# Three weight buffers and written-out passes in a two-layer mixture-of-experts kernel

**Trace summary.** The page is one execution under the profiler, slowest core; times in us unless marked ns, Lnnn a source line. Parts: engine busy times, 40 slices in busy tenths (PEclk is TensorE's granted clock), DMA queues, the critical chain, the costliest instruction groups (busy, mean ns, idle before and its releaser), DMA issues. The chain is left out here.

```text
span 1557.8 us, 18601 instructions
## 1 busy us (share of the span) xinstructions
PE 1285.5 (83%) x6770; PEld 746.9 (48%) x6770; DVE 449.3 (29%) x1204; ACT 382.9 (25%) x1006; POOL 183.2 (12%) x226
## 2 busy tenths in 40 slices
PE   3899999999987929887877958999998397887883
PEld 1377777776774513232322326878764132332232
DVE  0444445534542141111010144233333211010014
ACT  1244443544342111111111132222223011010011
POOL 0021101111110021111111001111100311111100
PEclk9999999999998969999998989999999598898896
DMA  9554233433022266999999872343204499999973
GB/s 380 228 235 179 112 123 124 180 130 156 21 112 111 85 279 263 405 414 398 404 417 403 358 305 96 102 135 107 74 4 202 176 381 398 410 414 394 409 319 128
DMA packets 50226, 372.90 MB, mean 239 GB/s; under 512 B 8460, under 2 KB 24180, under 8 KB 29940
## 3 DMA queue, kind: packets, MB, share of 16 engines
q1 hardware_dynamic: 43700, 359.47, 58.1%
q0 software_dynamic: 6464, 12.61, 2.5%
HBM read 362.49 MB, written 16.90 MB: 244 GB/s over the span
## 5 line engine op out<-in xcount | busy, mean ns | idle before, releaser
L1947 PE MATMUL bank<-slot,scr 128*64 128x512 f32 x608 | 308.1, 666 | 91.6 <-DMA slot<-in_w_u 89.6
L1949 PE MATMUL bank<-slot,scr 128*64 128x512 f32 x608 | 308.1, 666 | 0.0
L1947 PEld LDWEIGHTS bank<-slot,scr 128*64 128x64 f32 x608 | 89.1, 152 | 282.7 <-issue 183.7
L2049 DVE TENSOR_TENSOR scr<-scr,bank 64x512 f32<-64x512 f32 x38 | 26.2, 690 | 417.8 <-ACT scr L2014 417.8
L1966 PE MATMUL bank<-slot,scr 128*64 128x512 f32 x304 | 138.4, 598 | 1.0 <-DVE scr L2054 1.0
L1968 PE MATMUL bank<-slot,scr 128*64 128x512 f32 x304 | 138.5, 598 | 0.0
L663 PE MATMUL bank<-hnP,slot 128*128 128x387 f32 x384 | 131.6, 489 | 1.3 <-issue 1.3
L2014 ACT ACTIVATE scr<-bank 64x512 f32<-64x512 f32 x38 | 22.4, 590 | 382.0 <-PE bank L1949 382.0
L663 PEld LDWEIGHTS bank<-hnP,slot 128*128 128x128 f32 x384 | 70.0, 190 | 44.1 <-issue 1.8
L1341 PE MATMUL bank<-yT,slot 128*128 128x384 f32 x256 | 86.8, 500 | 5.0 <-DMA slot<-in_w_out 3.7
L1949 PEld LDWEIGHTS bank<-slot,scr 128*64 128x64 f32 x608 | 89.1, 152 | 0.0
(11 more groups left out here) (309 smaller groups left out, 1877.3 us busy)
## 6 DMA issues: line engine op xcount, KB each, us to landing
slot<-in_w_g SPq DMA_DIRECT2D x38, 2048.0 KB, 17.5
slot<-in_w_u SPq DMA_DIRECT2D x38, 2048.0 KB, 22.9
slot<-in_w_d SPq DMA_DIRECT2D x38, 2048.0 KB, 24.4
slot<-in_ada_w SPq DMA_DIRECT2D x24, 2048.0 KB, 13.1
slot<-in_gdn_w SPq DMA_DIRECT2D x8, 2048.0 KB, 9.8
slot<-in_mlstm_w SPq DMA_DIRECT2D x8, 2048.0 KB, 8.3
slot<-in_w_out SPq DMA_DIRECT2D x2, 4096.0 KB, 14.5
slot<-out_d SPq DMA_DIRECT2D x6, 1024.0 KB, 7.0
```

Source lines behind the costliest of these rows:

```text
L1947: gate = nc.tensor.matmul(bank[0:CAP, 0, :], x, w_gate[par][:, k, :], start=(k == 0), stop=(k == KD - 1))
L1949: up = nc.tensor.matmul(bank[CAP:2 * CAP, 1, :], x, w_up[par][:, k, :], start=(k == 0), stop=(k == KD - 1))
L2049: nc.vector.tensor_tensor(hid[0:CAP, :], sl[CAP:2 * CAP, :], bank[CAP:2 * CAP, 1, :], ALU.mult).then_inc(e["hid"], 1)
```

**Starting point.**

| | us |
|---|---|
| median of 3 runs | 1559.58 |
| lowest, highest | 1559.54, 1565.46 |
| the profiled execution: its own time | 1559.58 |
| the profiled execution: span from first to last instruction | 1557.8 |
| TensorE busy | 1285.5 (83% of the span) |
| VectorE / ScalarE / GpSimd busy | 449.3 / 382.9 / 183.2 |
| moved by DMA | 372.90 MB, mean 239 GB/s |

**Task.**

```python
D_MODEL, N_EXPERTS, N_GROUPS, TOP_K, D_FF = 1024, 16, 4, 2, 512     # SEQ 128 + DEC_SEQ 256 tokens

def _moe(h, router_w, router_bias, w_gate, w_up, w_down):
    x = h.reshape(B * T, D)
    probs = softmax(x @ router_w)
    sel = (probs + router_bias).reshape(-1, N_GROUPS, EXP_PER_GROUP)
    grp = argmax(sum(top_k(sel, TOP_K)[0], -1))
    _, local = top_k(take_along_axis(sel, grp), TOP_K)
    expert = grp * EXP_PER_GROUP + local
    w = take_along_axis(probs, expert); w = w / sum(w)
    gates = sum(one_hot(expert, N_EXPERTS) * w, axis=1)
    hid = silu(einsum('nd,edf->nef', x, w_gate)) * einsum('nd,edf->nef', x, w_up)
    return einsum('nef,efd->nd', hid * gates, w_down)

# per layer: x = x + g1 * mixer(norm(x));  x = x + g2 * moe(norm(x))
```

**Modification.** A third set of expert weight slots is laid over the tiles of normed activations and a part of the scratch, all of which now lie in one tensor with the slots. Pass p uses set p mod 3 for the first 16 passes, which are written out with constant experts; the further passes run in a loop with two sets, and there are at least two of them. Gate and up weights of the first expert are requested during the mixer, in layer 1 its down weights too; the rest of the first three experts after the mixer's output projection, interleaved with the stores of the normed tokens. After that each weight is requested when its set comes free. The layer 1 output projection's weights go to other slots and are requested after the first rows and states of its heads. Two output tiles alternate, so that an eviction waits for the scatter before the last one. Some semaphores of the mLSTM are replaced by others that it shares with the DeltaNet.

```diff
-        slot = sb("slot", [P, 6, SLOT])
+        SCR = 10752
+        PAD = T + 3
+        big = sb("big", [P, 6 * SLOT + KD * (PAD + 2 * T) + SCR])
+        slot = big[:, 0:6 * SLOT].rearrange("p (s n) -> p s n", s=6)
+        w_exp = big[:, 0:BUFS * 3 * SLOT].rearrange("p (b w n) -> p b w n", b=BUFS, w=3)
...
                 else:
                     wout_sync(sp, 0)
+                    gate_up_in(sp, 0, 0, 0)
...
-        WOUT_AT = (2, 0)
+        WOUT_AT = (2, 3)
...
-            sp.wait_ge(delta_mm, 2 * KD)
-            wout_sync(sp, 1)
             sp.wait_ge(gate_dve, G0 + 2)
...
             rows_and_states(1)
+            sp.wait_ge(cols_mm, 2)
+            wout_sync(sp, 1)
+            sp.wait_ge(delta_mm, 2 * KD)
+            gate_up_in(sp, 1, E, 0)
...
+                elif h + 1 < H:
+                    sp.wait_ge(m_vz_ps, NT * (h + 1))
+                    down_in(sp, 1, E, 0)
...
-        ysb = take(D)
+        ysb = take(2 * D).rearrange("p (s n) -> p s n", s=2)
...
             turn_tokens(0, 0)
-            gate_up(0, 0)
-            turn_tokens(1, 1)
-            turn_hidden(0, True)
-            with pe.Fori(1, n - 1, 2) as p:
-                gate_up(p, 1)
-                turn_tokens(p + 1, 0)
-                down(p - 1, 0)
-                turn_hidden(p)
-                gate_up(p + 1, 0)
-                turn_tokens(p + 2, 1)
-                outputs_taken(p - 1)
-                down(p, 1)
-                turn_hidden(p + 1)
-                outputs_taken(p)
...
+            for p in range(E):
+                gate_up(p, p % BUFS, loaded(layer, p))
+                turn_tokens(p + 1, (p + 1) % 2)
+                if p > 1:
+                    outputs_taken(p - 2)
+                if p > 0:
+                    down(p - 1, (p - 1) % BUFS, loaded(layer, p - 1))
+                turn_hidden(p, p == 0)
+
+            with pe.Fori(0, more, 2) as i:
+                gate_up(i + E, EVEN, i // 2 + 6)
+                turn_tokens(i + (E + 1), 1)
+                outputs_taken(i + (E - 2))
+                down(i + (E - 1), ODD, i // 2 + 6)
+                turn_hidden(i + E)
...
+            for p in range(E - 2):
+                pool.wait_ge(e["xp"], p + 3)
+                gather(p + 4, p % 2, 2 * p + 5)
+                scatter(p, p % 2, 2 * p + 6)
+                if p > 0:
+                    landed(p - 1, (p - 1) % 2)
...
+        def moe_first_sync(sp, layer):
+
+            x = layer * E
+            sp.wait_ge(delta_mm, KD * (2 * layer + 1))
+            if layer == 0:
+                down_in(sp, layer, x, 0)
+            gate_up_in(sp, layer, x + 1, 1)
+            down_in(sp, layer, x + 1, 1)
+            gate_up_in(sp, layer, x + 2, 2, ("w_g",))
+            route_sync(sp, layer)
+            sp.wait_ge(e_tr, 3 * layer + 3)
+            gate_up_in(sp, layer, x + 2, 2, ("w_u",))
+            sp.wait_ge(e_hn_out, 16 * NT * (layer + 1))
+            down_in(sp, layer, x + 2, 2)
+
+        def moe_sync(sp, layer, more):
             e = moe[layer]
+            for p in range(BUFS, E):
+                sp.wait_ge(e["up"], 2 * (p - 2))
+                gate_up_in(sp, layer, layer * E + p, p % BUFS)
+                if p > BUFS:
+                    sp.wait_ge(e["y_ps"], 2 * (p - 3))
+                    down_in(sp, layer, layer * E + p - 1, (p - 1) % BUFS)
...
+            with sp.Fori(0, more, 2) as i:
+                x = [expert(i + j) for j in range(3)]
+                wait_turn(sp, e["up"], i * 2 + 2 * (E - 1), e_place, 3 * layer + 3)
+                gate_up_in(sp, layer, x[1], EVEN)
+                wait_turn(sp, e["y_ps"], i * 2 + 2 * (E - 2), e_place, 3 * layer + 3)
+                down_in(sp, layer, x[0], ODD)
+                wait_turn(sp, e["up"], i * 2 + 2 * E, e_place, 3 * layer + 3)
+                gate_up_in(sp, layer, x[2], ODD)
+                wait_turn(sp, e["y_ps"], i * 2 + 2 * (E - 1), e_place, 3 * layer + 3)
+                down_in(sp, layer, x[1], EVEN)
```

More of the change, by code:

```diff
@@ L46 @@
 N_PASSES = E + MAX_MORE
+BUFS = 3
 FAR = 1 << 20
@@ L1933, in used, with gu_in, d_in, loaded @@
             return bank[:, b, :].rearrange("p (k c) -> p k c", c=P)[:, :, 0:CAP]
-        def moe_pe(pe, layer, n):
+        EVEN, ODD = 1, 0
+        def gu_in(layer, buf):
+            return gu_in2 if buf == 2 else moe[layer][f"gu_in{buf}"]
+        def d_in(layer, buf):
+            return d_in2 if buf == 2 else moe[layer][f"d_in{buf}"]
+        def loaded(layer, p):
+            before = layer * (E // BUFS) if p % BUFS == 2 else 0
+            return before + p // BUFS + 1
+        def moe_pe(pe, layer, more):
             e = moe[layer]
-            def loads(q, par, each):
-                return (q + 1 if par else q + 2) * (each // 2)
-            def gate_up(p, par):
+            def gathers(q, par):
+                return (q + 1 if par else q + 2) * 8
+            def gate_up(p, buf, loads):
                 pe.wait_ge(e["xg"], 2 * p + 2)
-                pe.wait_ge(e[f"gu_in{par}"], loads(p, par, 32))
+                pe.wait_ge(gu_in(layer, buf), loads * 32)
                 for k in range(KD):
                     x = xgT[:, k * CAP:(k + 1) * CAP]
-                    gate = nc.tensor.matmul(bank[0:CAP, 0, :], x, w_gate[par][:, k, :],
+                    gate = nc.tensor.matmul(bank[0:CAP, 0, :], x, w_exp[:, buf, 0, k * FF:(k + 1) * FF],
                                             start=(k == 0), stop=(k == KD - 1))
-                    up = nc.tensor.matmul(bank[CAP:2 * CAP, 1, :], x, w_up[par][:, k, :],
+                    up = nc.tensor.matmul(bank[CAP:2 * CAP, 1, :], x, w_exp[:, buf, 1, k * FF:(k + 1) * FF],
                                           start=(k == 0), stop=(k == KD - 1))
@@ L1954, in turn_tokens @@
             def turn_tokens(p, par):
-                pe.wait_ge(e[f"got{par}"], loads(p, par, 16))
+                pe.wait_ge(e[f"got{par}"], gathers(p, par))
                 for k in range(KD):
@@ L1984, in moe_pe, with moe_act @@
             turn_tokens(0, 0)
-            gate_up(0, 0)
-            turn_tokens(1, 1)
-            turn_hidden(0, True)
-            with pe.Fori(1, n - 1, 2) as p:
-                gate_up(p, 1)
-                turn_tokens(p + 1, 0)
-                down(p - 1, 0)
-                turn_hidden(p)
-                gate_up(p + 1, 0)
-                turn_tokens(p + 2, 1)
-                outputs_taken(p - 1)
-                down(p, 1)
-                turn_hidden(p + 1)
-                outputs_taken(p)
[L1999 to L2005, removed]
+            for p in range(E):
[12 more added lines that the diff above has]
+                turn_hidden(i + E)
+                gate_up(i + (E + 1), ODD, i // 2 + 7)
+                turn_tokens(i + (E + 2), 0)
+                outputs_taken(i + (E - 1))
+                down(i + E, EVEN, i // 2 + 6)
+                turn_hidden(i + (E + 1))
+            outputs_taken(more + (E - 2))
+            down(more + (E - 1), ODD, more // 2 + 6)
+        def moe_act(act, layer, more):
             e = moe[layer]
@@ L2014, in gate, with out @@
                 nc.scalar.activation(sl[CAP:2 * CAP, :], bank[0:CAP, 0, :], ACT.Silu).then_inc(e["silu"], 1)
-            def out(p):
+            def out(p, par):
                 act.wait_ge(e["y_ps"], 2 * p + 1)
                 act.wait_ge(e["y_free"], p + 1)
-                nc.scalar.activation(ysb[0:CAP, 0:512], bank[0:CAP, 5, :], ACT.Copy).then_inc(e["y_sb"], 1)
+                nc.scalar.activation(ysb[0:CAP, par, 0:512], bank[0:CAP, 5, :], ACT.Copy).then_inc(e["y_sb"], 1)
             def hidden(p):
@@ L2025, in moe_act, with moe_dve @@
             tokens(0)
[L2026 to L2029, removed]
+            for p in range(E):
                 gate(p)
                 tokens(p + 1)
-                out(p - 1)
+                if p > 0:
+                    out(p - 1, (p - 1) % 2)
                 hidden(p)
[L2034 to L2039, removed]
+            with act.Fori(0, more, 2) as i:
+                for j in range(2):
+                    gate(i + (E + j))
+                    tokens(i + (E + 1 + j))
+                    out(i + (E - 1 + j), 1 - j)
+                    hidden(i + (E + j))
+            out(more + (E - 1), 1)
+        def moe_dve(dve, layer, more):
             e = moe[layer]
@@ L2049, in product, with out @@
                 nc.vector.tensor_tensor(hid[0:CAP, :], sl[CAP:2 * CAP, :], bank[CAP:2 * CAP, 1, :], ALU.mult).then_inc(e["hid"], 1)
-            def out(p):
+            def out(p, par):
                 dve.wait_ge(e["y_ps"], 2 * p + 2)
                 dve.wait_ge(e["y_free"], p + 1)
-                nc.vector.tensor_copy(ysb[0:CAP, 512:1024], bank[CAP:2 * CAP, 6, :]).then_inc(e["y_sb"], 1)
+                nc.vector.tensor_copy(ysb[0:CAP, par, 512:1024], bank[CAP:2 * CAP, 6, :]).then_inc(e["y_sb"], 1)
             tokens(0)
-            product(0)
-            tokens(1)
-            with dve.Fori(1, n - 1) as p:
```

(92 more changed lines are left out.)

108 lines of the change are left out of this document (38 added, 70 removed).

**Estimate beforehand.** The prediction took the DMA transfers to set the pace in the expert passes. It summed 31 us (streams) + 6 (output tiles) - 3 (later first pass) = 34 us saved, giving 1526 us, range 1511 to 1545.

**After the run.** Run time went down by 1.1%.

The changed kernel takes 1544.86 us (median of 4 runs, 1544.44 to 1545.31) against 1561.93 us for the kernel before in the same comparison: ratio 0.9889, 95% interval 0.9865 to 0.9913. That is 17.1 us less, half of what was forecast. In the two profiled executions the span goes from 1557.8 to 1542.6 us, 15.2 us less.

The account below looks back on a forecast made before the run.

Parts of the forecast that it names:

- the streams: Expert passes of both layers: a third buffer takes one pass off each saturated stream, 15.5 us a layer, 31 us.
- the second output tile: End of each layer: last eviction goes without the scatter ahead, which takes 8.6 us to land; 3 us a layer, 6.
- a later first pass: Start of each expert stage: more weights ahead of the token stores delay it 1 to 2 us a layer, 3 in all.
- the gap that the forecast named: Ahead of the first pass: DMA share 0.59 and 0.47, both buffers full, queue waiting; one more expert fits these gaps.
- the low share at 500 to 540 us: Ahead of the first pass: DMA share 0.08, put down to both buffers being full and the queue waiting.
- TensorE was no limit: Expert passes: TensorE, at about 12.5 us a pass, should still be faster than the stream.
- The rival that was named: Written-out passes stall on instruction loads behind saturated weights: 48 us against the 34, about 1574 us; slower 0.04.

**Why the forecast was twice the gain.**

The forecast was 1526 us: 31 us from the streams, 6 us from the second output tile, less 3 us for a later first pass. The kernel gained 17.1 us, and 15.2 us between the two profiled executions. Three terms failed, by 6 to 8 us each: the mLSTM, which the sum left out, the streams and the second output tile.

**The main cause of the gain was named rightly.** The DMA engines have free time ahead of each layer's first pass; the third set, with the first expert fetched during the mixer, moves one more expert's 6.29 MB into it, and the saturated stream behind it is one pass shorter. The bytes didn't go into the gap that the forecast named, though: just ahead of the first pass's end, where the queue stands for want of a free buffer, the share was 0.59 and 0.47 in the two layers before (580 to 620 us, 1220 to 1260 us) and is 0.50 and 0.41 after. They went into the time while the mixer runs (in layer 0 share 0.28 before and 0.52 after at 460 to 500 us) and right behind it (0.80 and 0.98 at 540 to 580 us). And the low share at 500 to 540 us, which the forecast put down to full buffers as well, is none of these: the kernel before requests no expert weights until 536 us. With the third expert requested only after the first pass's products, and all else as changed, the kernel took 1566.51 us against 1557.08 us for the kernel before beside it, and its streams 309.7 and 280.7 us against 296.2 and 267.3 us in the changed kernel: the whole gain is gone. TensorE was no limit, as forecast: it ran 12.2 us a pass where weights lay ready, against 16.4 us a pass where they didn't. The rival that was named, written-out passes that stall on loads of their code, didn't come about: where weights lay ready, a pass of the loop before took 12.2 us too.

**The largest loss came from counting the fetch during the mixer as free.** The sum has no term for the mLSTM, and there the change lost 8.3 us. (In layer 0's mixer the fetch did cost nothing: the first token store comes at 553.0 us in both kernels.) The fetch and the output projection's weights, 8 MB, stand ahead of head 2's own weights, which land 28.3 us after their request; TensorE waits 4.29 us for them and then does 16 products in 7.12 us instead of 5.33 us. With both requests moved behind later heads the wait is gone, those products take 5.33 us, and the mLSTM's stretch takes 298.8 us instead of 305.5 us in the changed kernel beside it. The other part of the 8.3 us, 1.8 us, is the norm and the gates ahead of head 0, part of them at 1.2 GHz (granted clock 0.88 and 0.83 of 2.4 GHz over that stretch against 0.97 and 1.00 before). Head 0's projections start 31.3 us after the read-back's request here, 29.5 us in the one profile of the kernel before, and 29.1 to 32.8 us in six more executions with the third set. It could have been seen: the kernel before requests the output projection's weights at 919.67 us, well ahead of the heads' rows, and the diff puts them and the fetch between those rows and head 2's weights.

The Trainium skill ("DMA: Bandwidth & Descriptors", section "Queues, rings and completion order") says that SyncE owns one queue row and that each DMA engine takes that row's descriptors in ring order. This trace agrees: 2 MB that land 7.8 to 17.7 us after their request in the kernel before take up to 28.3 us behind 8 MB of the same queue.

**The streams were mis-sized: 24.3 us, not 31 us.** The forecast was 15.5 us a layer, 6.29 MB at the full stream's rate. From the first products' end to the read-back the layers take 12.2 and 12.1 us less; requesting the third expert's weights only after the first pass's products costs 13.5 and 13.4 us against the same profile. Without that early fill the streams are 1.3 us longer each than before, so the fill gave 13.5 us and the rest of the change cost about 1.3 us of it. The step that failed is the rate: the DMA engines were busy for the same mean share of the stretch as before (0.96 and 0.95), but moved 381 and 375 GB/s in it, not 386 and 381. Why isn't settled. That more requests outstanding slow the stream was tried: with the requests of the tenth and later passes held back as late as with two sets, the weights moved at 385.4 and 383.9 GB/s in the full part of the stream, within what the kernels with written-out passes show among themselves (380.7 to 387.1 GB/s), while the kernel before shows 390.4 and 386.5 GB/s. Code fetched during the stream is no large part: by the trace five or six packets of 16 KB, of about 1 us each, and two of 8 KB in the twelve or so passes of a layer's stream.

**The second output tile was worth nothing; 6 us were counted.** The 8.6 us of a scatter's landing is a median over passes that nearly all lie under the full stream. At the end of a layer no weights move any more: in the kernel before, the scatter ahead of the last eviction landed 3.1 us after its issue in layer 1 and 3.2 us in layer 0, just as the last down products ended, and the eviction started 0.16 us behind them. From the last down products to the read-back it is 4.93 us before and 4.95 us after in layer 1, 4.36 and 4.30 us in layer 0. The median of a page was used for the one transfer whose surroundings differ.

**The later first pass came out near its size, by another route:** 3.6 us in layer 0 and 0.3 us in layer 1, against 3 us in all. The forecast gave as the reason that the token stores wait behind more weights. They do, landing 15.7 and 11.3 us after their request, 6.0 and 5.5 us before. But the first gather waits for the list of tokens, which comes later still. In layer 0 the list's read is requested 29.5 us after the stores, 25.8 us before, in a stretch in which the DMA engines are fuller (share 0.98 against 0.80); that is the 3.6 us. In layer 1 it is 24.0 and 24.1 us, and the first pass is hardly later although the stores are. So the size was in part luck. With nothing of the first expert fetched in the mixers, and so 4 MB more ahead of the stores in layer 0 and 6 MB more in layer 1, the first pass came 10.7 and 13.0 us later than in the changed kernel, and the kernel took 1559.63 us against 1556.62 us for the kernel before beside it: the list's read was then requested 3.6 us later in layer 0, and stood behind 2 MB of weights in the queue.

**Not forecast: 3.1 us less at the end.** The last norm's 16 products took 5.46 us after and 7.44 us before; the granted clock was 0.50 until 1544 us before, in the middle of them, and 1.00 over all of them after. That is 2.0 us of it. Whether the change has a part in it stays open: in seven executions with the third set the end took 29.6 to 30.6 us, in the one profile of the kernel before 32.8 us.

The parts sum to the two profiled executions: -24.3 + 3.9 + 8.3 - 3.1 = -15.2 us.

**What to carry to other kernels.**

Where a stream is saturated and the queue idles ahead of it for want of a buffer, another buffer pays up to one pass of the stream (here 12 of 15.5 us), as long as the compute engine is faster than the stream (here 12.2 us a pass). Since the share just ahead of the first pass's end is still 0.50 and 0.41, one more buffer might pay again; no run tried it. But look at what the early bytes stand ahead of in the queue, both where they are requested (the mLSTM's head 2: 4 us of waiting and a slower clock behind it) and at the start of the stream (the list of tokens: 10 us and more). Request them behind the transfers that have a near deadline. Price a wait by the transfer that ends it, in its own surroundings, and not by a median taken under load.

**What the runs showed of the hardware beside this.**

TensorE's clock turned a short wait into a longer one, in three executions of four. In the changed kernel TensorE had stood idle for over 4 us ahead of head 2's projections; as they ran, the granted clock fell:

```profile
986.00:988.00 2.00, 1.29 (x4) 0.84 (x5) 0.63 (x1) 0.00 (x0) 0.00 (x0) 0.93 1.23 320
988.00:991.00 3.00, 3.00 (x6) 1.50 (x5) 0.00 (x0) 0.00 (x0) 0.00 (x0) 0.50 0.99 381
991.00:995.00 4.00, 4.00 (x19) 2.77 (x18) 0.24 (x1) 1.13 (x4) 1.55 (x1) 0.98 0.52 217
```

These stretches have the columns of the first fence; the third value from the end is the granted clock as a share of 2.4 GHz. The 16 products took 7.12 us; in three other executions with a wait of 3.1 to 4.1 us there they took 8.38, 7.94 and 5.43 us, and without a wait 5.33 us. So the wait's length alone doesn't tell the outcome: over these products the mean granted clock was 0.64 after a wait of 3.11 us and 1.00 after one of 3.75 us. The same work ahead of the first expert stage ended between 548.0 and 555.0 us in five profiled executions of kernels that are the same up to there, 7.0 us apart, and two of one and the same kernel lie 5.0 us apart; that is up to half of the gain under study: stretches between fixed points of the trace settled what the whole times could not.
